# Prompt attention: the low part of the keys meets only the high part of the queries, for two heads on the two row halves of TensorE

## The diff under test

The product with the keys' low part takes only the queries' high part: the term (queries' low) x (keys' low) is no longer computed. For odd heads the place of the high and low part in `q2` is swapped, so that two neighbouring heads have their high part on different row halves, and their two products with the keys' low part have 64 rows each, on the two halves of the array. For odd heads ScalarE now writes the high part twice: to the half where the low part's subtraction reads it, and to its place. Scores are issued two heads at a time: first both products with the keys' high part, then both with the low part.

```diff
+            def rounded(e, g):
+                return half(e ^ (g % 2))
...
-                    def scores(G, g):
+                    def scores(G, first):
                         kv, br, i = groups[G]
-                        e, u, n = kv % 2, 4 * G + g, (i + 1) * P
-                        if u >= 3:
-                            pe.wait_ge(S["x"], u - 2)
+                        e, n = kv % 2, (i + 1) * P
                         if (br, i) == (0, 0):
-                            pe.wait_ge(S["ql"], 4 * kv + g + 1)
+                            pe.wait_ge(S["ql"], 4 * kv + first + 2)
                         pe.wait_ge(S["kl"], 2 * kv + br + 1)
-                        q = q2[e][:, g, i * P:(i + 1) * P]
-                        pe.matmul(PS[:, BS + u % 3, 0:n], q, k2h[e][:, br, 0:n], start=True, stop=False)
-                        pe.matmul(PS[:, BS + u % 3, 0:n], q, k2l[e][:, br, 0:n], start=False, stop=True).then_inc(S["s"], 1)
+                        for g in (first, first + 1):
+                            u = 4 * G + g
+                            if u >= 3:
+                                pe.wait_ge(S["x"], u - 2)
+                            pe.matmul(PS[:, BS + u % 3, 0:n], q2[e][:, g, i * P:(i + 1) * P], k2h[e][:, br, 0:n], start=True, stop=False)
+                        for g in (first, first + 1):
+                            r = rounded(e, g)
+                            pe.matmul(PS[:, BS + (4 * G + g) % 3, 0:n], q2[e][r, g, i * P:(i + 1) * P], k2l[e][r, br, 0:n],
+                                      start=False, stop=True).then_inc(S["s"], 1)
...
-                    for g in range(3):
-                        scores(0, g)
+                    scores(0, 0)
                     compress()
-                    scores(0, 3)
+                    scores(0, 2)
...
-                            if G + 1 < NG:
+                            if G + 1 < NG and g % 2 == 0:
                                 scores(G + 1, g)
...
-                        act.copy(q2[e][half(e), g, :], qT[half(e), 4 * (kv // 2) + g, 0:SEQ]).then_inc(S["qh"], 1)
+                        row = qT[half(e), 4 * (kv // 2) + g, 0:SEQ]
+                        if g % 2:
+                            act.copy(q2[e][half(1 - e), g, :], row)
+                        act.copy(q2[e][half(e), g, :], row).then_inc(S["qh"], 1)
...
-                        dve.tensor_tensor(q2[e][half(1 - e), g, :], qT[half(e), 4 * (kv // 2) + g, 0:SEQ],
+                        dve.tensor_tensor(q2[e][rounded(1 - e, g), g, :], qT[half(e), 4 * (kv // 2) + g, 0:SEQ],
                                           q2[e].bitcast(F32)[half(e), g, :], ALU.subtract).then_inc(S["ql"], 1)
```

More of the change, by code:

```diff
@@ L2445, in _ @@
                     state_roots()
-                    for g in range(3):
+                    for g in range(2):
                         exp(0, g)
@@ L2449, in _ @@
                     act.copy(raw[:, 1, :], PS[:, BT + 1, 0:P]).then_inc(C["raw"], 1)
-                    exp(0, 3)
+                    for g in range(2, GQA):
+                        exp(0, g)
                     for G in range(NG):
@@ L2632, in _ @@
                     dve.tensor_copy(raw[:, 0, :], PS[:, BT, 0:P]).then_inc(C["raw"], 1)
-                    smallest(0, 3)
+                    for g in range(2, GQA):
+                        smallest(0, g)
                     for G in range(NG):
```

## What the kernel has to compute

```python
s_s = jnp.einsum('btkgd,btknld->btkgnl', q, k_sel, preferred_element_type=f32) * scale \
    + jnp.moveaxis(s_bias, -1, 3)
p_s = masked_softmax(...)
o_s = jnp.einsum('bkgtm,...->btkgd', p_s, v_sel ...)
...
s_w = jnp.einsum('btkgd,bskd->bkgts', q, wkv[..., 0, :], preferred_element_type=f32) * scale + head_bias(w_dist)
p_w = masked_softmax(s_w, w_mask)
o_w = jnp.einsum('bkgts,bskd->btkgd', p_w, wkv[..., 1, :].astype(f32))
o = g[..., 0:1] * o_c + g[..., 1:2] * o_s + g[..., 2:3] * o_w
```

## Where the time went without the edit

| | before |
|---|---|
| time, median of 3 (lowest to highest) | 1808.87 us (1807.93 to 1810.07) |
| profiled execution, own time | 1810.31 us |
| its span | 1808.5 us |
| TensorE busy in the span | 1626.3 us (90%) |
| granted TensorE clock, mean | 0.955 |
| VectorE, ScalarE, GpSimd busy | 997.4, 735.8, 385.9 us |
| prompt attention, from its first to its last score, 948.3 to 1121.9 us: TensorE / VectorE / ScalarE busy | 158.05 / 107.71 / 119.90 us of 173.6 us |

### One profiled run, no edit

How to read it: one execution, slowest core, us unless ns; L and a number is a source line. 1 busy time by engine, 2 the same in 40 slices (tenths; PEclk the granted TensorE clock), 3 DMA queues, 4 the chain that set the end, 5 groups by cost and what they waited for, 6 DMA issues and landing times. The chain is left out here.

```text
span 1808.5 us, 38680 instructions
## 1 busy us (share of the span) xinstructions
PE 1626.3 (90%) x15939; PEld 1517.6 (84%) x15939; DVE 997.4 (55%) x1708; ACT 735.8 (41%) x1176; POOL 385.9 (21%) x308
## 2 busy tenths in 40 slices
PE   3579999999979999989868899787996899999996
PEld 3579999999979999988746677556996899999996
DVE  5477777752251136735565665545326877777223
ACT  0454444531153212224347666345327444445112
POOL 0245555400000000001200000451003455551000
PEclk8889999999989999998879999898998899999998
DMA  9634555242114233321261002683221233332221
GB/s 290 233 111 144 168 169 156 80 120 80 48 53 120 79 84 79 84 70 51 66 160 44 25 18 73 225 265 112 84 59 47 73 97 97 97 96 83 80 80 53
DMA packets 258975, 187.71 MB, mean 104 GB/s; under 512 B 29892, under 2 KB 228032, under 8 KB 258659
## 3 DMA queue, kind: packets, MB, share of 16 engines
q1 hardware_dynamic: 249224, 171.33, 32.5%
q10 hardware_dynamic: 9596, 14.18, 2.5%
HBM read 174.04 MB, written 24.81 MB: 110 GB/s over the span
## 5 line engine op out<-in xcount | busy, mean ns | idle before, releaser
L916 PE MATMUL PS<-f_h_h,f_out_w_h 128*128 128x288 f32 x704 | 151.1, 296 | 0.8 <-DVE f_h_l L1132 0.8
L841 PE MATMUL PS<-f_x,f_wr_h 128*128 128x288 f32 x672 | 139.8, 302 | 12.3 <-DVE f_x L1070 12.3
L916 PE MATMUL PS<-f_h_l,f_out_w_h 128*128 128x288 f32 x704 | 150.7, 295 | 0.0
L916 PE MATMUL PS<-f_h_h,f_out_w_l 128*128 128x288 f32 x704 | 150.7, 296 | 0.0
L841 PE MATMUL PS<-f_x,f_ws_h 128*128 128x288 f32 x672 | 137.1, 296 | 2.1 <-DVE f_e L1097 1.4
L1127 DVE TENSOR_TENSOR f_out_w_l<-f_out_raw,f_out_w_h 128x1408 fp32r<-128x1408 f32 x32 | 52.0, 1624 | 155.8 <-ACT f_out_w_h L984 155.8
L841 PE MATMUL PS<-f_x,f_wa_h 128*128 128x288 f32 x672 | 135.8, 296 | 0.9 <-DVE f_wa_l L1074 0.9
L841 PEld LDWEIGHTS PS<-f_x,f_wr_h 128*128 128x128 f32 x672 | 111.2, 194 | 12.7 <-issue 12.7
L795 POOL TENSOR_TENSOR f_sr<-f_raw,f_raw 128x512 f32<-128x512 f32 x42 | 88.2, 2100 | 144.7 <-PE PS L841 143.8
L916 PEld LDWEIGHTS PS<-f_h_h,f_out_w_h 128*128 128x128 f32 x704 | 113.3, 189 | 1.3 <-DVE f_h_l L1132 1.3
L916 PEld LDWEIGHTS PS<-f_h_l,f_out_w_h 128*128 128x128 f32 x704 | 113.2, 188 | 0.0
(11 more groups left out here) (460 smaller groups left out, 4268.3 us busy)
## 6 DMA issues: line engine op xcount, KB each, us to landing
f_raw<-in_ffn_w_in SPq DMA_DIRECT2D x88, 512.0 KB, 5.3
f_out_raw<-in_ffn_w_out SPq DMA_DIRECT2D x32, 704.0 KB, 4.7
arena<-in_cache_slc_kv SPq DMA_DIRECT2D x60, 256.0 KB, 4.2
mq_raw<-in_w_in SPq DMA_DIRECT2D x20, 512.0 KB, 3.8
arena<-in_cache_cmp_kv SPq DMA_DIRECT2D x32, 256.0 KB, 11.3
arena<-in_cache_cmp_kv ACTq DMA_DIRECT2D x32, 256.0 KB, 8.6
arena<-in_cache_win_kv SPq DMA_DIRECT2D x8, 1024.0 KB, 7.9
mo_raw<-in_w_out SPq DMA_DIRECT2D x16, 512.0 KB, 4.0
```

The source lines that it names most:

```text
L841: m = pe.matmul(PS[:, bank, 0:HALF], a[:, k, :], b[:, k, :], start=(start and k == 0 and n == 0), stop=(k == KD // 2 - 1 and n == 2), skip ...
L916: end = pe.matmul(PS[:, 2 * c + half, 0:HALF], a[:, k, :], b[:, q, half * HALF:(half + 1) * HALF], start=(q == 0 and n == 0), stop=(q == K ...
```

## Expected

Prompt attention was taken as bound by TensorE, with ScalarE close behind. Saved products 5 plus order 2.5, minus copies 1.2 and 1.8, gave 4.5 us less: 1804.4 us, between 1798 and 1810.

## Timing with the edit

Run time went up by 1.8%.

| | before | after |
|---|---|---|
| time, median (lowest to highest) | 1808.4 us (1807.91 to 1810.07) | 1844.19 us (1836.64 to 1844.38) |
| ratio, 95% interval | 1 | 1.0185 [1.0164, 1.0207] |
| span of the profiled execution | 1808.5 us | 1842.4 us |

The change makes the kernel slower by 1.85%, about 34 us (35.8 us between the medians). Of the 33.9 us between the two spans, 28.2 lie in the prompt's attention itself, 1.6 ahead of its first score and 4.1 behind its last. The next two fences are the stretch from its first to its last score, before and after (columns: length, busy time and instructions of each engine, granted clock of TensorE as a share of 2.4 GHz, DMA share, GB/s).

What follows compares the result with a forecast made beforehand.

Steps and rivals of the forecast that it cites:

- The saving of up to 9.9 us on the low products: Prompt attention, TensorE: one of two low-part products per pair of heads goes if row halves run at once; 5 us counted.
- The order as a gain of 2.5 us: Prompt attention: a group's last score and exponential come a step earlier; 2.5 of TensorE's 7.2 us wait given back.
- The extra copies on ScalarE: Eight copies of 0.61 us: two in the opening cost 1.2 us, six in nearly full groups expose 1.8 us.
- The way to end slower: Half-height products run one after the other, nothing saved, all copies on the path: 4.9 us more, 1813.8 us; slower given 0.11.
- The compression: Sign from the earlier profile that products on different array parts overlap: 256 records of 128 columns in 5.4 us, 21 ns each.

## Looking back

### Why the prediction was wrong

The forecast was 4.5 us less; the kernel takes 34 us more, 1.85% [1.64, 2.07]. Two causes make it, each shown alone: **TensorE pays 0.15 to 0.2 us each time it goes from full-height to half-height products or back, and with two high products in a row it stands before a PSUM bank that VectorE has not emptied**. With single half-height low products and nothing else changed the kernel took 1848.87 us; with all products at full height and only the scores issued in pairs it took 1826.11 us. (A high or low product is one with the keys' high or low part; the stage is the prompt's attention from its first to its last score.)

| median, ratio to before | high products one to a step | high products in pairs |
|---|---|---|
| low products of full height | 1810.54 us, 1.0007 (low ones in pairs) | 1826.11 us, 1.009 |
| low products of half height, with extra copies | 1821.94 us, 1.0065 | 1844.19 us, 1.0185 (the change) |

- **The saving of up to 9.9 us on the low products, 5 of it let through, failed.** The step took the full-height distances between neighbours, halved the low products' share, and had no term for the change of the array's shape. That the halves overlap was right: a pair of 512 columns takes 0.43 us, a lone half-height product 0.42. But a full-height product of 512 columns takes 0.23, so two of them one after the other cost 0.47, and the change of shape eats the gain there and more than the gain at smaller widths. With full height the same pair takes 1.04 us, high and low products together, with half height 1.09. The medians of uninterrupted pairs at full clock, high and low products together, from 128 to 512 columns, are 0.13, 0.17, 0.12 and 0.05 us longer with half height: with 16 pairs of each width 16 x 0.47 = 7.5 us more in place of 5 less. The kernel of 1848.87 us has twice as many changes of shape, 256.
- **The order as a gain of 2.5 us failed.** A group's last score does come earlier, and TensorE's wait for the exponentials fell from 6.9 to 3.7 us. But TensorE works in order. Before, the transposes and values of a step stood between two scores, and VectorE emptied a bank meanwhile; in pairs the second high product holds those back until VectorE is through, and the wait grew from 4.7 to 13.4 us, and to 14.0 with full-height pairs. The pairs alone cost 16 us; with each high product back in its step, and the low products still in pairs, nothing clear of noise is left (1810.54 us). The forecast looked at what the pair brings forward and not at what stands behind it in TensorE's queue.
- **The clock was left out.** In the stage it is 0.99 granted before and 0.92 after: 3.5 and 32 us at 1.2 GHz, so up to 16 - 2 = 14 us of the 28 as far as TensorE set the pace. Full-height pairs have 0.94, and with each high product back in its step it is 0.99 again. Five of the seven falls to 1.2 GHz after come right behind a wait of 1.2 to 3.9 us ahead of a high product, but waits of 2.0 us passed without one, before and after, and with single half-height low products the clock fell (0.93) with hardly a wait. That the waits lower the clock is therefore likely, and not shown. Of the 10.9 us by which the full-height pairs lengthen the stage, 5.9 are standing (186.0 - 164.4 against 175.1 - 159.4) and 5.0 longer busy time of the same products, for which the lower clock is large enough (22 - 3.5 = 19 us more at half speed, up to 9).
- **The extra copies on ScalarE, 3.0 us forecast, were sized about right**: alone they cost 4 us, interval 0.2 to 7.6. Of them 1.2 us were to fall in the opening, and the first score starts 1.6 us later (949.9 in place of 948.3).
- **The way to end slower was named, but for another reason and too small.** It had the halves run one after the other, and the kernel at 1813.8 us; the halves did run at once.
- **Whether the two causes do more together than alone is not shown.** Apart they cost 0.9% and 0.65%, together 1.85%; the 0.3% between lies within the intervals, about 0.4% when combined. In the stage, by one profiled execution each, the pairs cost 186.0 - 175.1 = 10.9 us at full height and 201.5 - 182.2 = 19.3 us at half height. One way in which they could meet is VectorE, which cannot empty a bank while it waits for ScalarE's copies of the queries: these waits are 8.7 us before, 12.2 with the extra copies alone, 17.9 with full-height pairs and no extra copies, and 20.7 after. How much of the time comes so was not tried.
- **Behind the stage 4 us are left open.** From the last score to the end both kernels that issue the high products in pairs need 691.0 (the change) and 691.9 us (full height), the others 685.4 to 687.2. No run shows why.

The trace before had a sign of the first cause. The products with the values use the array in another shape (128 rows x 32 columns), and 67 times, when TensorE goes over to them from the transposes, the load stands still for 0.17 us with no engine waited for. The waits of TensorE's weight loads before, and a product of 512 columns right behind the values, which takes 0.33 us to the next start where another takes 0.23:

```profile
PEld PS L2342 <- issue: 11.2, 67, 0.2
```
```profile
1009.83 0.66 PE L2342 MATMUL PS<-arena 128*32 128x65 f32 x32
1010.42 0.50 PE L2316 MATMUL PS<-pa_kh,pa_q 128*128 128x512 f32 x1
1010.75 0.40 PE L2317 MATMUL PS<-pa_kl,pa_q 128*128 128x512 f32 x1
1010.99 0.27 PE L2327 MATMUL PS<-sq,arena 128*128 128x128 f32 x1
```

The compression (256 small products of 64 rows x 32 columns, 21 ns each), from which the overlap was argued, has all its products in one shape, back to back; it shows the overlap and not the change.

### What to carry to other kernels

Before products are moved to a part of TensorE's array, count how often it has to change its shape and charge each change at the price that the trace shows where it already changes (0.1 to 0.2 us here): a half-height pair between full-height neighbours gains nothing unless it saves more than two changes cost. Before work is issued in pairs on an engine that works in order, ask what the second half waits for and what stands behind it in the queue: with three banks and two of them taken at once, work that used to hide the emptying of a bank is held back by it. (Whether a fourth bank would have freed the pairs was not tried.) Where only one part of a pair needs its partner (here the low products), pair that part and leave the rest in its step.

### What was not expected of the hardware

- A change between 128-row and 64-row products costs about 0.2 us at 2.4 GHz from 256 columns on, and 0.15 at 128, in both directions: starts 0.31 us apart at 256 columns where they were 0.11.
- With the low products of single heads at half height, TensorE is busy by the profile for 205 of the stage's 207 us, and yet its granted clock there is 0.93, all of it in one stretch of some 30 us (about 1007 to 1037) in which TensorE's products show no wait for another engine. So in this run the lower clock can't be put down to such waits. What lowered it stays open.

```profile
945.20:1152.50 207.30, 205.13 (x3240) 136.06 (x3238) 110.97 (x403) 120.45 (x229) 12.89 (x20) 0.93 0.12 36
```
